# Expert weights in 2 MB transfers with rows of 16 KB instead of 1 MB transfers with rows of 8 KB

## The edit

Two chunks of a matrix now come in one transfer, `HALF = 2`. The rows of `w1` are dealt to chunks in another way: partition `p` holds rows `8 p` to `8 p + 7`, so chunk `c` is the rows `8 p + c`, and two chunks are 16 KB that lie together in HBM. A transfer has 128 rows of 16 KB and fills two slots that lie together. It waits for both of them, that is, for two steps. Of the first refills (units 8 and 9 of the new, double size) and the last four units, each half has its own transfer of 1 MB. The gather takes every eighth channel (`columns_of`), so that the gathered tokens' channels match the rows. The order in which slots are first filled is new as well, and which step of the front each waits for.

```diff
+HALF = 2
...
-UNITS = [(n, kind, c, k) for n, kind, c in STEP for k in range(2)]
-FIRST = [15, 6, 7, 8, 9, 10, 11, 0, 1, 12, 13, 14, 5, 3, 2, 4]
+UNITS = [(n, kind, c // HALF, k) for n, kind, c in STEP if c % HALF == 0 for k in range(2)]
+DOUBLES = SLOTS // HALF
+X_DOUBLES = X_SLOTS // HALF
+FIRST = [3, 4, 5, 0, 6, 7, 1, 2]
+IN_HALVES = {DOUBLES, DOUBLES + 1} | set(range(len(UNITS) - 4, len(UNITS)))
+
+def transfers():
+    for i in range(0, len(UNITS), 2):
+        for h in range(HALF):
+            for j in (i, i + 1):
+                if j in IN_HALVES:
+                    yield j, h
+                elif h == 0:
+                    yield j, None
...
-    w1_v = w1.rearrange("e (c p) n -> e c p n", p=P)
-    w2_v = w2.rearrange("e (p c r) n -> e c p (r n)", p=P, r=ROWS)
+    w1_v = w1.rearrange("e (p c r) n -> e c p (r n)", p=P, r=HALF)
+    w2_v = w2.rearrange("e (p c r) n -> e c p (r n)", p=P, r=ROWS * HALF)
...
+        def unit_slot(j, side):
+            return HALF * FIRST[j % DOUBLES] + side
+
+        def columns_of(ap, c):
+            return ap.rearrange("p (q c) -> p c q", c=C)[:, c]
...
-            for i, (n, kind, c, k) in enumerate(UNITS):
-                slot = unit_slot(i)[0]
-                if i >= SLOTS:
-                    sp.wait_ge(s_mm, (i - SLOTS) // 2 + 1)
+            for j, side in transfers():
+                n, kind, c, k = UNITS[j]
+                slot = unit_slot(j, side or 0)
+                if j >= DOUBLES:
+                    sp.wait_ge(s_mm, HALF * ((j - DOUBLES) // 2) + (HALF if side is None else side + 1))
                 elif slot < 2 * N_IN - F_SLOTS:
                     sp.wait_ge(proj, N_IN)
                 elif slot < 2 * N_FRONT - F_SLOTS:
-                    half, part = (slot + F_SLOTS) // 2 - N_IN, slot % 2
-                    if part == 1:
-                        sp.wait_ge(oconv, 2 - half)
-                    else:
-                        sp.wait_ge(oproj, 3 + half)
+                    sp.wait_ge(oproj, slot // 2 + 2)
                 elif slot < F_SLOTS:
                     sp.wait_ge(proj, slot // 2 + 1)
-                elif slot < 15:
+                else:
                     sp.wait_ge(prod, N_GROW + 2)
-                sp.dma_start(ring[:, slot], weight(2 * n + k, kind, c)).then_inc(full[slot], 16)
+                if side is None:
+                    sp.dma_start(ring[:, slot:slot + HALF].rearrange("p s n -> p (s n)"), weight(2 * n + k, kind, c))\
+                      .then_inc(full[slot], 16)
+                else:
+                    cols = slice(side * 4 * CW, (side + 1) * 4 * CW)
+                    sp.dma_start(ring[:, slot], weight(2 * n + k, kind, c)[:, cols]).then_inc(full[slot], 16)
...
-                        d = (4 * hf + c) * P
-                        last = mm(ps[:, gather_bank(n, hf), c * P:(c + 1) * P], n2[:, t, d:d + P], sel[:, t, :],
+                        last = mm(ps[:, gather_bank(n, hf), c * P:(c + 1) * P], columns_of(n2[:, t], 4 * hf + c), sel[:, t, :],
```

More of the change, by code:

```diff
@@ L252, in filled @@
             return full[pos % F_SLOTS], 16 * (pos // F_SLOTS + 1)
[L254 to L258, removed]
+        filled_at = {}
+        fills_of = {s: len(range(s, 2 * N_FRONT, F_SLOTS)) if s < F_SLOTS else 0 for s in range(SLOTS)}
+        for j, side in transfers():
+            s = HALF * FIRST[j % DOUBLES] + (side or 0)
+            fills_of[s] += 1
+            for part in range(HALF) if side is None else (side,):
+                filled_at[j, part] = full[s], 16 * fills_of[s]
+        def unit_slot(j, side):
+            return HALF * FIRST[j % DOUBLES] + side
+        def columns_of(ap, c):
+            return ap.rearrange("p (q c) -> p c q", c=C)[:, c]
         def done(n, kind, c):
@@ L264, in done @@
             return sum(STEPS) * n + C * kind + c + 1
-        X_FULL = [max(unit_slot(i)[1] for i in range(len(UNITS)) if i % SLOTS == k) for k in range(X_SLOTS)]
+        X_FULL = [16 * fills_of[HALF * FIRST[k]] for k in range(X_DOUBLES)]
         def level_views(ap, hh):
@@ L332, in _ @@
                         for kind in (UP, DOWN):
-                            for c in range(STEPS[kind]):
+                            for c in range(STEPS[kind] // HALF):
                                 for k in range(2):
[L335 to L338, removed]
+                                    xu = 2 * (C // HALF * kind + c) + k
+                                    slot = unit_slot(xu % X_DOUBLES, 0)
+                                    sp.wait_ge(s_mm, sum(STEPS) * (PAIRS + i) + max(HALF * ((xu - X_DOUBLES) // 2 + 1), 0))
+                                    sp.dma_start(ring[:, slot:slot + HALF].rearrange("p s n -> p (s n)"),
+                                                 weight(es[k], kind, c)).then_inc(full[slot], 16)
                     sp.nop()
@@ L1234, in multiply @@
             def multiply(n, kind, c, filled_slots):
-                for slot, count in filled_slots:
-                    pe.wait_ge(full[slot], count)
+                for slot, sem_of, count in filled_slots:
+                    pe.wait_ge(sem_of, count)
                 first = isinstance(n, int) and n == 0
@@ L1253, in multiply @@
                     chunk, bank = (c, part) if kind == UP else (ROWS * c + part // 2, 4 + part % 2)
-                    for k, (slot, count) in enumerate(filled_slots):
+                    for k, (slot, sem_of, count) in enumerate(filled_slots):
                         at = slice(k * BLK, (k + 1) * BLK)
@@ L1260, in step @@
             def step(n, kind, c):
-                multiply(n, kind, c, [unit_slot(2 * STEP[n, kind, c] + k) for k in range(2)])
+                js = [2 * (STEP[n, kind, c] // HALF) + k for k in range(2)]
+                multiply(n, kind, c, [(unit_slot(j, c % HALF), *filled_at[j, c % HALF]) for j in js])
             def transpose_glu(n, hf):
@@ L1362, in _ @@
                             for c in range(STEPS[kind]):
-                                xus = [2 * (C * kind + c) + k for k in range(2)]
-                                multiply(n, kind, c, [(FIRST[xu % X_SLOTS],
-                                                       32 * i + X_FULL[xu % X_SLOTS] + 16 * (xu // X_SLOTS + 1))
+                                xus = [2 * ((C * kind + c) // HALF) + k for k in range(2)]
+                                multiply(n, kind, c, [(unit_slot(xu % X_DOUBLES, c % HALF),
+                                                       full[unit_slot(xu % X_DOUBLES, 0)],
+                                                       32 * i + X_FULL[xu % X_DOUBLES] + 16 * (xu // X_DOUBLES + 1))
                                                       for xu in xus])
```

## What the kernel has to compute

```python
def expert_block(args):
    xb, e = args
    hdn = xb @ w1[e] + b1[e]                     # w1[e]: 1024 x 2048
    h_glu = jnp.minimum(hdn[:, :D_FF], SWIGLU_LIMIT)
    h_lin = jnp.clip(hdn[:, D_FF:], -SWIGLU_LIMIT, SWIGLU_LIMIT)
    act = h_glu * jax.nn.sigmoid(SWIGLU_ALPHA * h_glu) * (h_lin + 1.0)
    return act @ w2[e] + b2[e]                   # w2[e]: 1024 x 1024
...
h = h + jnp.concatenate([a_out, b_out], axis=-1) @ w_out[l]
n2 = _rmsnorm(h, norm2_w[l])
h = h + _moe(n2.reshape(bn * t_len, d), ...)
return _rmsnorm(h, final_norm_w)
```

## The kernel as it stood

| | |
|---|---|
| median of 3 runs | 1142.24 us (1140.14 to 1146.34) |
| the profiled execution | 1140.42 us, its span 1138.6 us |
| TensorE matmul busy | 1036.9 us (91%) |
| VectorE, ScalarE busy | 301.0 us (26%), 137.7 us (12%) |
| read from HBM | 425.01 MB, 374 GB/s over the span |
| DMA packets | 67630, of them under 8 KB 18384 |
| the chain that ended last | TensorE 63%, DMA 33% |
| expert weights | 384 transfers of 1 MB, 26.9 us from issue to landing |

### Its profile

How to read it: one execution, slowest core, us unless ns; L and a number is a source line. 1 busy time by engine, 2 the same in 40 slices (tenths; PEclk the granted TensorE clock), 3 DMA queues, 4 the chain that set the end, 5 groups by cost and what they waited for, 6 DMA issues and landing times.

```text
span 1138.6 us, 13225 instructions
## 1 busy us (share of the span) xinstructions
PE 1036.9 (91%) x5546; PEld 469.6 (41%) x5546; DVE 301.0 (26%) x703; ACT 137.7 (12%) x205; POOL 2.9 (0%) x12
## 2 busy tenths in 40 slices
PE   6999998899999998989898989899898979898986
PEld 5886754334334343434233333333333424342332
DVE  2986523231212212112121203020302121211222
ACT  3011311011010101010101010101010100101011
POOL 1000000000000000000000000000000000000000
PEclk9999999899999999999999999999999999999999
DMA  9942354799999999999999999999999999999994
GB/s 340 350 185 81 149 205 168 321 401 420 420 422 421 420 421 421 421 421 422 420 421 421 420 422 421 421 422 420 421 422 421 420 421 421 421 421 420 422 421 171
DMA packets 67630, 426.98 MB, mean 375 GB/s; under 512 B 7812, under 2 KB 7984, under 8 KB 18384
## 3 DMA queue, kind: packets, MB, share of 16 engines
q1 hardware_dynamic: 65856, 424.03, 90.6%
q10 hardware_dynamic: 1712, 2.05, 0.6%
HBM read 425.01 MB, written 1.05 MB: 374 GB/s over the span
## 4 chain that ended last, share of the span: by engine, by line
PE 63%; DMA 33%; issue 2%; DVE 1%; SPq 1%; ACT 0%; DVEq 0%
PE ps L1256 38%; DMA ring<-in_w 32%; PE ps L1223 5%; PE ps L996 5%; PE ps L1300 3%; PE ps L982 3%; PE ps L1084 2%; PE ps L992 1%; PE ps L1282 1%; DMA ring<-in_w_in 1%; SPq L324 1%; PE ps L1039 1%; PE ps L1231 0%; PE ps L1272 0%; PE ps L1311 0%
## 5 line engine op out<-in xcount | busy, mean ns | idle before, releaser
L1256 PE MATMUL ps<-ring,xg 128*64 128x512 f32 x2112 | 482.2, 598 | 28.4 <-issue 14.0
L1256 PEld LDWEIGHTS ps<-ring,xg 128*64 128x64 f32 x2112 | 148.1, 136 | 299.6 <-issue 292.1
L1256 PE MATMUL ps<-ring,aT 128*64 128x512 f32 x960 | 218.2, 596 | 42.8 <-DMA ring<-in_w 25.6
L845 DVE TENSOR_TENSOR pre<-ps,b1T 128x256 f32<-128x256 f32 x64 | 24.2, 420 | 463.7 <-PE ps L1272 463.7
L1256 PEld LDWEIGHTS ps<-ring,aT 128*64 128x64 f32 x960 | 73.5, 136 | 164.9 <-issue 164.0
L887 DVE TENSOR_TENSOR h<-h,ps 128x512 f32<-128x512 f32 x64 | 44.1, 688 | 257.2 <-PE ps L1300 257.2
L1223 PEld LDWEIGHTS ps<-sel,n 128*128 128x128 f32 x512 | 62.6, 200 | 30.4 <-issue 23.5
L1223 PE MATMUL ps<-sel,n 128*128 128x128 f32 x512 | 68.6, 290 | 6.5 <-DVE sel L830 6.5
L506 ACT ACTIVATE xg<-ps 128x512 f32<-128x512 f32 x32 | 19.1, 597 | 436.6 <-PE ps L1223 436.6
L1300 PE MATMUL ps<-y,gsel 128*128 128x512 f32 x128 | 70.7, 640 | 0.8 <-ACT y L538 0.8
L996 PE MATMUL ps<-nT,ring 128*128 128x256 f32 x256 | 56.9, 381 | 0.0
(11 more groups left out here) (195 smaller groups left out, 430.9 us busy)
## 6 DMA issues: line engine op xcount, KB each, us to landing
ring<-in_w SPq DMA_DIRECT2D x384, 1024.0 KB, 26.9
ring<-in_w_in SPq DMA_DIRECT2D x14, 1024.0 KB, 15.0
ring<-in_w_out SPq DMA_DIRECT2D x4, 1024.0 KB, 8.4
h<-in_x SPq DMA_DIRECT2D x2, 512.0 KB, 4.2
wrow<-in_norm_w ACTq DMA_DIRECT2D x1, 512.0 KB, 10.9
wrow<-in_final_w ACTq DMA_DIRECT2D x1, 512.0 KB, 3.6
out<-h SPq DMA_DIRECT2D x1, 512.0 KB, 3.1
out<-h SPq DMA_DIRECT2D x2, 256.0 KB, 2.8
```

Source lines behind the costliest of these rows:

```text
L845: last = w.tensor_tensor(dst[:, :, at], src[:, :, at], b1T[:, part, bass.ds(es[k], 1)].to_broadcast([P, 4, BLK]), ALU.add)
L1256: last = mm(ps[at, bank, :], x[:, chunk, at], ring[:, slot, part * CW:(part + 1) * CW], start=(chunk == 0), stop=(chunk == C - 1))
```

## Forecast, written ahead of the run

The prediction took the DMA engines, fully busy at 421 GB/s from about 240 us, as the bound. From 1142 us, less 21 for the faster rate, plus 4 for double slots, it forecast 1125 us, range 1110 to 1146.

## Timing with the edit

The edit hardly moved the run time (+0.29%).

The kernel after takes 1145.38 us (median of 20 runs, 1142.82 to 1149.23) against 1141.8 us before in the same 20 rounds (1138.82 to 1146.34). The ratio is 1.0029, with a 95% interval of 1.0019 to 1.0039: slower by 0.3%, clear of the noise and on the other side of what was forecast. The profiled execution has a span of 1144.7 us against 1138.6 us, a larger distance than that of the medians, since the profiled execution of before was faster than its median and that of after slower.

The account below looks back on a forecast made before the run.

Parts of the forecast that it names:

- The stride of eight in the gather costs nothing: In the gather: reading every eighth channel adds 0 us, since strided weight loads take 194 ns against 200 without.
- The end is set by when the queue saturates, by bytes over rate, and by the tail: Whole kernel: the end follows from when the DMA queue fills, bytes over 421 GB/s, and some 16 us of tail.
- 431 GB/s, 21 us less: Weight transfers after the first step: 16 KB rows raise 421 to 431 GB/s, so 386 MB take 895 us, not 917.
- the straight line: DMA packet cost, drawn through 2 KB rows (89 ns) and 8 KB rows (311 ns): 15 ns per packet besides its bytes.
- A double slot costs 4 us, once, at the start: Between 220 and 240 us, short of free slots: waiting for two steps costs one step and neighbours, about 4 us.
- The tail keeps its transfers of 1 MB and stays: After the last weights land: the last transfers stay at 1 MB, so the some 16 us of tail does not change.
- The other side that the prediction named: Whole kernel: 421 GB/s is a ceiling or rows are cut again, only coarser slots remain, 1147 us; no separate chance given.
- TensorE can follow: Expert steps: TensorE keeps up with the faster queue, because it worked without a pause when it had a lead.

## Afterwards

### Why the prediction was wrong

The main cause of the outcome is the stride of eight in the gather. With the gather read contiguously and everything else of the change kept, the kernel took 1136.5 us, 8.9 us less than the 1145.4 us of the changed kernel and 0.4% faster than the 1141.9 us of before; with the stride alone put into the kernel before, that one took 1149.6 us, 7.7 us more. It turns the gain of the change into a loss.

- **"The stride of eight in the gather costs nothing."** This is the step that failed. It compared the gather's weight load, contiguous, at a mean of 200 ns, with that of a strided transpose, 194 ns. Those are two kinds of operation. A fairer partner of the strided transpose is a contiguous one, and the same trace held it: the transposes of `h`, in groups of four as the strided ones are. Here from the kernel after, whose durations (ns min/median/max) are within 1 ns those of before, first the contiguous, then the strided transposes:

```profile
L1186 PEld LDWEIGHTS ps<-cst,h x16: 140/141/223, 164.8 to 177.2; 128*128 128x128 f32 x16
```

```profile
L1300 PEld LDWEIGHTS ps<-cst,hid x16: 185/193/207, 632.3 to 696.5; 128*128 128x128 f32 x16
```

  So the two rows differ by 52 ns a load. That is a hint at the stride's price and no test of it: contiguous transposes at 8 us, sixteen in a row, took 226 ns a load. The gather was tested, by the two runs above, and there, where matmuls and not transposes follow the loads, the stride's price was 142 ns a load (192 to 334 at the median, full clock), or 126 ns from one matmul to the next (1.98 us for 16 to 4.00). The Trainium skill, SBUF — State Buffer, section "Door 1: The DMA port swizzle", has a note that bears on it: SBUF is read in lines of 16 bytes, so that float32 can be strided by up to four elements for free and pays beyond. The gather agrees with that at a stride of 32 bytes, 334 ns against 192; no run here tried four elements.

- **"The end is set by when the queue saturates, by bytes over rate, and by the tail."** This held up to the last pair: the queue was full from about 300 us on in every kernel. It also says where the stride's 4 us a pair count: not in the middle, where the rate was 428 GB/s with and without it, but before the first step and in the stretch where the queue waits for freed slots. From 187 to 250 us the queue moved 260 GB/s in the changed kernel, 304 with the contiguous gather, and 327 in the kernel before. So 8 us were lost and not 64. By the traces of before and of before with the stride, the first gather took 2.6 us more (part of it at the lower clock) and the second pair's 2.3 us more; behind the third pair's the queue fell short once more (326 GB/s between 275 and 280 us, 429 in before), which can account for the rest. The last stretch did not hold: in the changed kernel the last landing on the chain is 58.9 us before the end, and what follows is TensorE's own work.

- **"431 GB/s, 21 us less."** The mechanism was right, its size was not. The rate is 428 GB/s, and 386 MB at 428 in place of 421 GB/s are 15.0 us less. At these rates a packet of 8 KB takes one of 16 engines 311 ns and one of 16 KB 612 ns, about 10 ns saved for each pair and not 15; the straight line rested on the front's 2 KB rows, at a stretch with other transfers in it. With the rows of `w1` cut to 8 KB in transfers of the same 2 MB the rate fell to 423 GB/s and the kernel took 1145.7 us, so it is the row and not the number of transfers. The Trainium skill, DMA: Bandwidth & Descriptors, section "Where 436 GB/s comes from", puts the ceiling of the ports into SBUF at 435 GB/s; the 428 here is consistent with it, and no run shows the ceiling itself. The same section has reads from HBM bound at about 358 GB/s; the 421 and 428 GB/s measured here, on one core, lie above that, so it was not the bound.

- **"A double slot costs 4 us, once, at the start."** This held: with the contiguous gather, putting the first 16 refills and not only the first two in halves gave 3.9 us (1136.5 to 1132.6 us). The forecast was one step of 3.6 us "and its neighbours", with no sum behind it, and the ratios' intervals are about 2 us either way, so the close match is partly luck.

- **"The tail keeps its transfers of 1 MB and stays."** This was wrong: the time from the last weights' landing to the end went from 16 to 20 us. With the last eight units in halves and not only the last four, the kernel went from 1132.6 to 1129.75 us, 2.9 us less. TensorE had fallen behind before the last four came.

The sum in measured terms, from 1141.8 us: the stride 8.9, the first refills 3.9, the last transfers 2.9, and all the rest of the change -12.1 (from 1141.9 to 1129.75 us), which gives 1145.4. The rate by itself should give -15.0; the 3 us between were not measured one by one. The terms were measured in this order only, one on top of the other, each to about 2 to 4 us. With every transfer cut to 1 MB and a contiguous gather, the double slots cost 4.8 us in all (1146.8 against 1142.0 us) and not 3.9 + 2.9. Without the stride the kernel still took 11.5 us more than the 1125 forecast: 6 us of that are the rate, 2.9 the last transfers, and 2.6 stay open.

The other side that the prediction named was 1147 us, for the case that 421 GB/s is a ceiling or that the rows are cut again. The measured 1145.4 us lies near it by chance: the rate did rise, and another cost took the gain.

"TensorE can follow" held in the middle, but by little: a pair takes it 57.3 us with the strided gather (from the start of one pair's gather at 377.1 us to the next pair's at 434.4 us), and the queue 58.8 us (25.17 MB at 428 GB/s).

### What to carry to other kernels

When a change of layout for the DMA makes an operand strided, price the stride from two rows that differ in the stride alone, the same operation with the same shape; here a strided transpose's 194 ns said nothing about the 334 ns of the strided load in the gather. When the queue is the bound, ask of every added cost whether it lies before the queue is full, where it moves the end, or after it, where it is free as long as TensorE keeps up. Coarser slots pay twice, at the queue's start and at its end, so the finer ones belong on as many transfers as TensorE needs to get through these two; here 16 and 8 did better than 2 and 4, and no other numbers were tried.

### What the runs showed of the hardware

- A weight load of 128x128 float32 from SBUF took 192 ns contiguous and 334 ns with a stride of eight elements, in the gather's matmuls, at the full granted clock. At a granted clock of 0.5 it took 333 ns contiguous and 335 ns strided. Transposes of `h` (contiguous) and `hid` (stride of eight) showed 141 and 193 ns.
- Rows of 16 KB moved 428 GB/s and rows of 8 KB 421 GB/s, on one core with a full queue; half as many transfers, at rows of 8 KB, did not help.
- With the double slots and the contiguous gather, TensorE's granted clock was 0.98 to 0.99 between 300 and 1050 us in the mean, where it was 1.00 before with the finer transfers. The queue was the bound there, and no difference in time was seen from it. At the end it is otherwise: in the kernel with the contiguous gather and the finer transfers at both ends TensorE waited 2.4 us for weights until 1072.0 us, the granted clock was 0.77 between 1070 and 1075 us, and its next two steps took 8.78 us where the changed kernel's took 7.09 us at the full clock. They lie on the chain that ended last, so up to 1.7 us of the end may be theirs; no run tested it.
